# Four heads' forget gates ahead of the values, in eight accumulation banks, and a denser weave for the other four

## What was changed

F0 to F3 now go first, in one unit FQ of eight steps; their four results of 1,024 columns fill all eight accumulation banks. A weight tile of FQ holds two feature blocks of all four heads (it is gathered from four tiles of the stream in pieces of 256 columns) instead of one head's eight blocks. The first x block and the first weight tile come in halves, the first half tile on ScalarE's DMA queue, and the small vectors move to the head of SyncE's queue. x blocks 4 to 7 get buffers of their own. F4 to F7 are woven with the own units at 13 or 14 steps per unit, eight of them own, instead of 16. The work on the gates and heads 0 to 3 (scales, sigmoids, scans, turns, state, scores, output) moves to earlier steps of the list. The number of products for gates, values and own units stays the same.

```diff
+FIRST = 4
+UNITS = ([f"F{h}" for h in range(HEADS)] + ["V0", "q", "g", "ga", "v", "u", "gb", "V1", "wa", "wb", "wo"]
          + [f"gu{j}" for j in range(NGU)] + ["down"])
...
-def woven(own, gates):
+WEAVE = {"q": "oofoofoofooff", "g": "oofoofofoofoff", "ga": "oofoofoofooff", "v": "oofoofoofooff",
+         "u": "oofoofofoofoff", "gb": "oofoofoofooff"}
+def woven():
+    gates = [step for h in range(FIRST, HEADS) for step in steps_of(f"F{h}")]
     steps = []
-    for k in range(KC):
-        steps += own[:2] if k == 0 else own[k + 1:k + 2]
-        steps.append(gates[k])
+    for unit in OWN_UNITS:
+        own = steps_of(unit)
+        steps += [own.pop(0) if which == "o" else gates.pop(0) for which in WEAVE[unit]]
+        assert not own
+    assert not gates
     return steps
 STEPS = (
-    [("F01", k) for k in range(KC)]
+    steps_of("FQ")
     + steps_of("V0")
-    + [step for own, gates in zip(OWN_UNITS, ("F2", "F3", "F4", "F5", "F6", "F7"))
-       for step in woven(steps_of(own), steps_of(gates))]
+    + woven()
...
-LOADS = [("x", 0), ("w", 0), ("w", 1)] + [("x", _k) for _k in range(1, KC)] + [("w", _t) for _t in range(2, N_TILES)]
-STREAM = ([("x", 0), ("head", 0), ("head", 1), ("x", 1), ("w", 0), ("w", 1)] + [("x", _k) for _k in range(2, KC)]
-          + [("w", _t) for _t in range(2, N_TILES)])
+X_APART = 4
+X_SLOT = RAW_SLOTS + len(LATE_RAW)
+FIRST_SPLITS = [("w0", 0), ("x0", 0), ("x0", 1), ("w0", 1), ("x", 1), ("x", 2), ("w", 1), ("x", 3), ("x", 4), ("w", 2),
+                ("x", 5), ("x", 6), ("w", 3), ("x", 7)]
+LOADS = [("w", 0), ("x", 0)] + FIRST_SPLITS[4:] + [("w", _t) for _t in range(FIRST, N_TILES)]
+STREAM = FIRST_SPLITS[1:] + [("w", _t) for _t in range(FIRST, N_TILES)]
...
+        raw += overlay(*[(f"x_apart{i}", [P, D], F32) for i in range(KC - X_APART)])
...
+        fgt_late = overlay(*[(f"fgt{i}", [P, T], F32) for i in range(2, FIRST)])
...
-            if unit in ("F0", "F1"):
-                return [ps_b, proj[1]][int(unit[1])]
+            if unit in ("F0", "F1", "F2", "F3"):
+                return [proj[0], proj[1], ps_b, ps_a][int(unit[1])]
             if unit[0] == "F":
                 return proj[1]
...
+            sp.dma_start(vecs[:], vectors).then_inc(vec_loaded, 16)
             for kind, t in STREAM:
-                if kind == "head":
-                    sp.dma_start(raw[raw_slot(t)][:, 0:HEAD_COLS], w_stream[t, :, 0:HEAD_COLS]).then_inc(head_loaded[t], 16)
+                if kind == "x0":
+                    sp.dma_start(halved(raw[RAW_PLACE["x", 0][0]], t), halved(x_t[:, 0, :], t)).then_inc(x0_loaded[t], 16)
+                    continue
+                if kind == "w0":
+                    sp.dma_start(pair(raw[raw_slot(0)], t), pair_source(0, t)).then_inc(w0_loaded[t], 16)
                     continue
                 slot, before, _count = RAW_PLACE[kind, t]
                 if before and before[0] == "x":
...
-                src = x_t[:, t, :] if kind == "x" else w_stream[t]
-                cols = slice(HEAD_COLS if kind == "w" and t < 2 else 0, D)
-                sp.dma_start(raw[slot][:, cols], src[:, cols]).then_inc(raw_loaded[slot], 16)
+                if kind == "w" and t < FIRST:
+                    four = raw[slot].rearrange("p (h c) -> p h c", c=PAIR_COLS)
+                    sp.dma_start(four, w_stream[0:FIRST, :, PAIR_COLS * t:PAIR_COLS * t + PAIR_COLS
+                                                ].rearrange("h p c -> p h c")).then_inc(raw_loaded[slot], 16)
+                    continue
+                sp.dma_start(raw[slot][:], x_t[:, t, :] if kind == "x" else w_stream[t]).then_inc(raw_loaded[slot], 16)
...
-            act.dma_start(vecs[:], vectors).then_inc(vec_loaded, 16)
+            act.dma_start(pair(raw[raw_slot(0)], 0), pair_source(0, 0)).then_inc(w0_loaded[0], 16)
...
-            for kind, t in STREAM[:KC + EARLY + 2]:
-                if (kind, t) == ("x", 0):
+            for kind, t in FIRST_SPLITS:
+                if kind == "w0":
+                    split_w0(t)
+                elif kind == "x0":
                     act.wait_ge(vec_loaded, 16)
-                if kind == "head":
-                    split_head(t)
+                    split_x0(t)
                 elif kind == "x":
                     split_x(t)
-                    if t:
-                        square_x(t - 1)
...
-                    copy_f(1)
-                    copy_f(0)
+                    for h in range(FIRST):
+                        copy_f(h)
...
-                elif at == ("F2", 1):
+                elif at == ("V0", 6):
+                    forget(2)
+                elif at == ("V0", 7):
+                    forget(3)
+                elif at == ("q", 3):
                     keys_by_token(0)
-                elif at == ("F2", 4):
+                elif at == ("q", 5):
                     keys_by_token(1)
-                elif at == ("g", 3):
-                    forget(2)
+                elif at == ("q", 7):
+                    keys_by_token(2)
+                elif at == ("g", 0):
+                    keys_by_token(3)
+                elif at == ("g", 1):
+                    own_sums(0)
+                elif at == ("F4", 7):
+                    own_keys(0)
                 elif at == ("g", 7):
-                    keys_by_token(2)
-                elif at == ("ga", 1):
+                    forget(4)
+                elif at == ("F5", 2):
                     gain_gate()
-                elif at == ("ga", 2):
-                    forget(3)
-                elif at == ("ga", 4):
-                    own_sums(0)
-                elif at == ("ga", 6):
-                    keys_by_token(3)
-                elif at == ("ga", 7):
-                    own_keys(0)
-                elif at == ("v", 1):
+                elif at == ("ga", 0):
                     own_scores(0)
-                elif at == ("v", 2):
-                    forget(4)
-                elif at == ("v", 4):
+                elif at == ("ga", 3):
                     head_norm(0)
-                elif at == ("v", 6):
+                elif at == ("ga", 5):
                     head_norm_end(0)
                 elif at == ("F5", 5):
                     keys_by_token(4)
-                elif at == ("u", 0):
+                elif at == ("F5", 7):
                     split_turned(o_lo[0][:], halved(ps_b, 1), o_hi[0][:], o_hi_ready, 1, o_lo_ready)
+                elif at == ("v", 3):
+                    forget(5)
+                elif at == ("F6", 4):
+                    keys_by_token(5)
                 elif at == ("u", 1):
                     ln_stats()
                 elif at == ("u", 3):
                     ln_apply()
-                elif at == ("u", 4):
-                    forget(5)
...
+            def gate_products(h, b, which, hi, lo, k):
+                a, h_part = {"hi hi": (hi, h_hi), "hi lo": (hi, h_lo), "lo hi": (lo, h_hi)}[which]
+                return nc.tensor.matmul(halved(proj_of(f"F{h}"), b), a, halved(h_part[:, k, :], b),
+                                        start=(k == 0 and which == "hi hi"), stop=(k == KC - 1 and which == "lo hi"))
+            def four_weights(h, k):
+                t = k // 2
+                ws = slice(PAIR_COLS * h + P * (k % 2), PAIR_COLS * h + P * (k % 2) + P)
+                return w_hi[hi_slot(t)][:, ws], w_lo(t)[:, ws]
+            def four_first():
+                for pair_of in range(2):
+                    heads = (2 * pair_of, 2 * pair_of + 1)
+                    pe.wait_ge(w0_hi_ready, pair_of + 1)
+                    for b in range(2):
+                        pe.wait_ge(h_hi_ready, b + 1)
+                        for h in heads:
+                            gate_products(h, b, "hi hi", *four_weights(h, 0), 0)
+                        pe.wait_ge(w0_lo_ready, pair_of + 1)
+                        for h in heads:
+                            gate_products(h, b, "lo hi", *four_weights(h, 0), 0)
+                        pe.wait_ge(h_lo_ready, b + 1)
+                        for h in heads:
+                            gate_products(h, b, "hi lo", *four_weights(h, 0), 0)
+            def four_step(k):
+                if k % 2 == 0:
+                    wait_tile(k // 2)
+                pe.wait_ge(h_hi_ready, k + 2)
+                pe.wait_ge(h_lo_ready, k + 2)
+                for h in range(FIRST):
+                    for which in ("hi hi", "hi lo", "lo hi"):
+                        for b in range(2):
+                            last = gate_products(h, b, which, *four_weights(h, k), k)
+                    if k == KC - 1 and h < FIRST - 1:
+                        last.then_inc(first_done, 1)
+                if k % 2:
+                    last.then_inc(tiles_done, 1)
...
-                elif at == ("F2", 2):
+                elif at == ("q", 4):
                     turn_keys(1)
-                elif at == ("g", 1):
+                elif at == ("q", 6):
+                    turn_keys(2)
```

(168 more changed lines are left out.)

92 lines of the change are left out of this document (41 added, 51 removed).

## The program it belongs to

```python
h = rms_norm(x, norm_mix_g)
u, v, q, f_logit, i_val, g_out, gate_a, gate_b = split(h @ w_in)      # eight matrices of 1024 x 1024
a = gmlp_spatial_gating(gelu(u), gelu(v), ...)
f = lb + (1 - lb) * sigmoid(f_logit); k = 1 - f                       # eight heads of 128 columns
o = hgrn2_chunkwise(q, f_logit, i_val, lb)                            # S_t = diag(f_t) S_{t-1} + k_t^T v_t, o_t = S_t^T q_t
o = head_norm(o) * silu(g_out)
x = x + (sigmoid(gate_a) * (a @ w_branch_a) + sigmoid(gate_b) * (o @ w_branch_b)) @ w_out
x = x + (silu(gate) * up) @ w_down       # gate, up = split(rms_norm(x) @ w_gate_up), 2816 columns each
return rms_norm(x)
```

## The kernel as it stood

| what | us |
|---|---|
| three timed runs: median (lowest, highest) | 434.82 (431.61, 477.39) |
| profiled execution: its own time | 428.68 |
| its span on the slowest core, core 2 (all cores 422.7 to 427.0) | 427.0 |
| TensorE busy / weight loads / VectorE / ScalarE | 410.1 / 340.5 / 307.3 / 242.3 |
| TensorE busy of 10 us: from 80 / 90 / 130 / 200 | 9.71 / 9.78 / 9.78 / 8.65 |
| VectorE busy of 10 us: from 130 / 140 / 180 / 190 | 9.24 / 9.58 / 8.68 / 8.69 |
| DMA in 10 us from 110 / 130 / 170 (GB/s) | 206 / 246 / 288 |

### Profiler output for the unedited kernel

One profiled execution on the slowest core, in us unless ns is written; L12 is line 12 of the kernel. 1 busy time (PEld: TensorE's weight loads), 2 busy tenths in 40 slices (PEclk: granted clock), 3 DMA queues, 4 the chain that ended last, 5 costly groups with the idle time before them and its releaser, 6 DMA issues.

```text
span 427.0 us, 5232 instructions; the slowest of 8 cores (422.7 to 427.0 us)
## 1 busy us (share of the span) xinstructions
PE 410.1 (96%) x1962; PEld 340.5 (80%) x1962; DVE 307.3 (72%) x336; ACT 242.3 (57%) x268; POOL 9.2 (2%) x24
## 2 busy tenths in 40 slices
PE   8899999999999999998999999999999999999793
PEld 7687888878888898886888888898888788897582
DVE  2793845546769947789798445384889999878893
ACT  3966310535568824784555135445779687777750
POOL 2000210000000001000000000000000000000000
PEclk9899999999999999999999999999999999999998
DMA  7784151356758517776475053587999999999911
GB/s 184 235 224 147 51 148 50 93 204 197 220 173 246 181 67 191 271 231 193 151 210 184 1 196 149 196 271 263 300 341 335 337 320 332 339 331 316 348 60 50
DMA packets 25000, 88.97 MB, mean 208 GB/s; under 512 B 2960, under 2 KB 3216, under 8 KB 24976
## 3 DMA queue, kind: packets, MB, share of 16 engines
q1 hardware_dynamic: 23904, 85.47, 62.4%
q0 software_dynamic: 928, 3.15, 2.7%
q10 hardware_dynamic: 144, 0.02, 0.0%
HBM read 88.10 MB, written 0.53 MB: 208 GB/s over the span
## 4 chain that ended last, share of the span: by engine, by line
PE 80%; DMA 7%; DVE 6%; ACT 3%; issue 3%; SPq 0%; ACTq 0%
PE proj L1382 12%; PE proj L1384 12%; PE proj L1386 12%; PE proj L1331 5%; PE proj L1333 5%; PE proj L1335 4%; DMA late_raw<-w_stream 4%; PE proj L1260 3%; PE proj L1261 3%; PE proj L1262 3%; PE ps_b L1424 3%; DMA raw<-x_t 2%; PE ps_a L1260 2%; PE ps_b L1262 2%; PE ps_b L1261 2%
## 5 line engine op out<-in xcount | busy, mean ns | idle before, releaser
L761 DVE TENSOR_TENSOR w_lo<-raw,w_hi 128x1024 fp32r<-128x1024 f32 (+1 forms) x78 | 93.6, 1215 | 55.3 <-ACT w_hi L505 55.3
L505 ACT CAST w_hi<-raw 128x1024 fp32r<-128x1024 f32 (+1 forms) x78 | 80.8, 1043 | 92.4 <-PE proj L1386 37.5
L761 DVE TENSOR_TENSOR late_split<-late_raw,late_split 128x1024 fp32r<-128x1024 f32 x33 | 39.9, 1220 | 0.0
L505 ACT CAST late_split<-late_raw 128x1024 fp32r<-128x1024 f32 x33 | 34.4, 1050 | 7.4 <-DMA late_raw<-w_stream 7.3
L1331 PE MATMUL proj<-h_hi,w_hi 128*128 128x512 f32 x112 | 35.9, 402 | 0.0
L1333 PE MATMUL proj<-h_lo,w_hi 128*128 128x512 f32 x112 | 35.0, 394 | 0.0
L1335 PE MATMUL proj<-h_hi,w_lo 128*128 128x512 f32 x112 | 34.6, 390 | 0.0
L1382 PE MATMUL proj<-w_hi,h_hi 128*128 128x512 f32 x96 | 30.2, 395 | 1.6 <-DVE w_lo L761 1.6
L761 DVE TENSOR_TENSOR late_split<-late_raw,w_hi 128x1024 fp32r<-128x1024 f32 x22 | 26.8, 1220 | 4.4 <-ACT w_hi L505 4.3
L1384 PE MATMUL proj<-w_lo,h_hi 128*128 128x512 f32 x96 | 29.7, 390 | 0.0
L1386 PE MATMUL proj<-w_hi,h_lo 128*128 128x512 f32 x96 | 29.6, 390 | 0.0
(11 more groups left out here) (255 smaller groups left out, 814.8 us busy)
## 6 DMA issues: line engine op xcount, KB each, us to landing
raw<-w_stream SPq DMA_DIRECT2D x97, 512.0 KB, 4.9
late_raw<-w_stream SPq DMA_DIRECT2D x55, 512.0 KB, 8.9
raw<-x_t SPq DMA_DIRECT2D x8, 512.0 KB, 5.0
raw<-w_stream SPq DMA_DIRECT2D x2, 384.0 KB, 9.9
spatial<-w_spatial POOLq DMA_DIRECT2D x1, 512.0 KB, 5.3
hgrn_g<-rows POOLq DMA_DIRECT2D x1, 512.0 KB, 5.9
mixed<-rows POOLq DMA_DIRECT2D x1, 512.0 KB, 6.6
ln_b<-rows POOLq DMA_DIRECT2D x1, 512.0 KB, 7.7
```

The source lines that it names most:

```text
L505: nc.scalar.copy(hi[:, cols], src[:, cols]).then_inc(w_hi_ready, 1)
L761: nc.vector.tensor_tensor(lo[:, rest], src[:, rest], f32(hi[:, rest]), ALU.subtract).then_inc(w_lo_ready, 1)
```

## On the chip

The edit cost 0.95% of the run time.

The changed kernel takes 436.27 us (median of 9 runs, 434.0 to 481.93), the kernel before 432.07 us beside it; the ratio is 1.0095 with a 95% interval of 1.0072 to 1.0118. In the longest run (481.93 us) the cores of one die showed a granted clock of only 0.81 to 0.82, and such runs are left out of every ratio. The changed kernel is slower by about 4 us, and a gain of about 4 us had been forecast. The profiled execution took 434.0 us with a span of 432.2 us on its slowest core, core 3; the cores lie between 426.7 and 432.2 us.

What follows compares the result with a forecast made beforehand. TensorE was taken to bound the kernel; 434.8 - 4.5 (start) + 1.5 (weave waits) was given as about 431.5 us, drawn to 430.5 by the faster half of the old runs. No range was stated; the other side was 442 us.

Steps and rivals of the forecast that it cites:

- TensorE bounds the kernel, and the products stay: Whole kernel: after the first 13 us TensorE stands still only some 2 us up to 210 us; the change keeps its products.
- The start gains 4.0 to 4.9 us: Start: of 4.9 us lost, only a 0 to 0.5 us wait for the second x block remains, with no clock fall.
- The weave makes 1 to 4 us of new waits, less 1 us of old ones: Weave: fewer steps per own unit leave 2.1 us per tile instead of 2.5, so scans reach TensorE more often.
- The cycle of the high-part buffers: Weave: with three w_hi buffers for own tiles, about 7.3 falls to 6.3 us; use, rounding and subtraction take 3.7 plus hand-overs.
- VectorE's scans: Weave: a 2.04 us scan with neighbours, some 4 us in a row, reaches TensorE more often; three such heads remain.
- The way to the other side that was named: Weave: VectorE and ScalarE in fixed order hold TensorE about 2 us at six places, 12 against 4.5 gained, giving 442 us.

## Review

### Why the prediction was wrong

The main cause of the measured slowdown (1.0095 of the kernel before): the denser weave of the last four heads with the own projections takes 5.1 us more than the same products took before (136.0 against 130.9 us, mean of the cores), because a weight tile's load, rounding and subtraction must now fit into a lead of 8.0 steps instead of 9.2, counted from the step that frees its raw buffer to the step that uses it. More than half of that is late loads, which a seventh raw buffer takes away: with it the weave took 132.5 us instead of 135.3 to 136.0, and the time was 0.995 of the kernel before instead of 1.0081 to 1.0095 (a part of that lies behind V1; the buffer gave the kernel before 0.6%, too, most of it there). The rest is mostly VectorE being late with splits and scalings. The start gives back only 2.8 us.

The forecast was about 431.5 us, a gain of some 4 us; its sum, 434.8 - 4.5 + 1.5, is 431.8. Step by step:

1. *TensorE bounds the kernel, and the products stay.* Right: V1 takes 43.6 us before and after, and the differences are waits at the start, at the end of V0 (0.6 us) and in the weave, but for about 1 us behind V1 that is not explained.

2. *The start gains 4.0 to 4.9 us.* This was to come from three losses of before, read from the slowest core of one trace: 0.96 us ahead of the first product, 2.0 us for the second x block (to shrink to 0 to 0.5 us) and 1.9 us of lowered clock. The gain was 2.8 us on the mean of the cores, and it is made up otherwise. The lowered clock went on all eight cores, but it had fallen on only five, 1.2 us on the mean. The first product came 2.2 us earlier (6.9 instead of 9.1 us). The waits behind it did not shrink: 1.0 us before, 1.2 after. The second block reached ScalarE at 11.5 us on the mean of the cores, 1.2 us later than before, and TensorE stood 1.3 to 1.6 us for it on four of the eight cores. That the total came as near as it did is in part luck.

3. *The weave makes 1 to 4 us of new waits, less 1 us of old ones.* This is the step that failed: 5.1 us in place of the 1.5 us that went into the sum. The cycle of the high-part buffers was priced, and VectorE's scans; the raw buffers, whose cycle also holds the load, were not. The lead was there to be counted from the step list: the whole steps between release and use fall from 8.2 to 7.0, at 1.36 us a step from 11.2 to 9.5 us. Loads issued between 150 and 172 us on the slowest core took 7.1 us to land in the median and one of them 9.1; with 1.05 us of rounding and 1.22 us of subtraction that makes 9.4 and 11.4 us. TensorE stood 3.3 us there until ga, the result of an own unit, was read out of the bank that the next own unit needs; ScalarE does that after it has rounded the late tile. A second term was put at nothing: on five of the eight cores the clock fell at that wait, 1.3 us of the 5.1 on the mean.

4. *The way to the other side that was named* (engines in a fixed order holding TensorE 2 us at each of six places, 12 us in all) was part of it. With only half of every weave tile rounded and subtracted, the waits on VectorE were gone but for 0.2 us on one core, and the weave took 132.3 us; but the wait behind the read of ga stayed at 1.0 to 3.2 us. With seven buffers it was the other way round, except on two cores, where 0.8 and 2.4 us of the wait behind ga were left.

5. Within each kernel a shorter lead costs more. Excess of the weave over the products' 130.9 us, or 152.7 for the kernel before: in the kernel before 10.1 us with a lead of 7.4 steps (five buffers), and 0.4 us less than with its six buffers with 11 (seven buffers); in the changed kernel 4.4 to 5.1 us with 8.0 (six buffers) and 1.6 with 9.6 (seven buffers). The lead is not all: with 9.6 steps the changed kernel still loses more than the kernel before with 9.2, and leaving out two loads of 512 KB that run beside the weights (the rows of a layer norm) shortened its weave by 2.1 to 2.9 us at the same lead.

6. What the change was worth beside this: with seven buffers in both kernels the ratio is 0.995 / 0.994 = 1.001, give or take some 0.5%. The start's gain (3.2 us between these two, the moved heads counted) is then mostly spent on waits, 2.0 us in the weave, mostly for VectorE, and 0.6 us at the end of V0. Whether another order of VectorE's work would keep it was not tried.

### What to carry to other kernels

Before making a stage denser, count for each stream buffer the whole steps between the release of a buffer and the use of what is loaded into it, multiply by the time of a step, and set that against load, rounding and subtraction together, with the longest landing time of the stage and not the median. Look at what the next engine in the line waits for: ScalarE's change from waiting for TensorE to waiting for loads showed the loss of lead more plainly than TensorE's own waits. A gain read from the slowest core of one trace belongs to that core; take the mean of the cores.

### What the hardware showed

Loads on another queue cost the weights dearly at a moment of short lead. Two loads of 512 KB each on GpSimd's queue took 7.4 and 9.5 us in the changed kernel (slowest core, 150 to 172 us; KB each, median us to landing):

```profile
raw<-w_stream SPq DMA_DIRECT2D x8, 512.0 KB, 7.1
mixed<-rows POOLq DMA_DIRECT2D x1, 512.0 KB, 7.4
ln_b<-rows POOLq DMA_DIRECT2D x1, 512.0 KB, 9.5
```

The first row is the weight stream beside them. Without these two loads ScalarE's longest wait for a weight tile fell from 3.4 to 6.2 us per core to 2.0 to 2.8.

The Trainium skill, on the page "DMA: Bandwidth & Descriptors", section "Queues, rings and completion order", says that each DMA engine takes packets in turn from the queues that have work for it. The runs agree in direction; they do not show the packets' order.

A wait of 3.3 us also cost clock: in the changed kernel, after TensorE had stood from 167.7 to 171.0 us, pairs of products took up to 0.85 us instead of 0.46, which is the lower of its two levels, 1.2 GHz, and the granted clock of the stretch was 0.68:

```profile
165.00:170.00 5.00, 2.75 (x12) 1.90 (x11) 3.32 (x3) 3.60 (x4) 0.00 (x0) 1.00 0.98 313
170.00:175.00 5.00, 3.97 (x11) 3.18 (x12) 3.17 (x5) 4.45 (x6) 0.00 (x0) 0.68 0.51 180
```

The five pairs from 171.74 to 175.6 us took 3.87 us instead of 5 x 0.46 = 2.3, so the wait cost about 1.6 us more than itself. The clock fell in the same place on four more cores, at waits of 1.8 to 3.5 us; on the other three, with waits of 1.6 to 1.9 us, it stayed at 1.00. So the length of the wait alone does not decide.
